# A hybrid attention and short-convolution decoder step: stores of the last rows on SP's queue, later requests for two row tiles, and a scratch of their own for the squares

## The chip, the cores and the metric

The kernel runs on one core of a Trainium2 chip. The core has five engines that run their own instruction lists: TensorE (PE) multiplies matrices, VectorE (DVE) and ScalarE (ACT) work on elements, GpSimd (POOL) and SyncE (SP) mostly issue DMAs here, and all meet only through semaphores. DMAs issued by SP use the hardware queue, those issued by POOL the software queue. The metric is the device time of one execution in microseconds, the median of several.

## The reference

One decoder layer is applied to 1024 prompt rows and to 32 sample rows (8 sequences of 4) of width 1024. What matters for the change is how it begins and how it ends:

```python
shift, scale, gate = jnp.split(c @ ada_w + ada_b, 3, axis=-1)
h = rmsnorm(x, norm_g) * (1 + scale[:, None, :]) + shift[:, None, :]
...                                   # u = h @ w_in, attention over blocks, short convolution
xp = merge_output(xp, gate, o_attn, y_conv, z, w_out[l])
y_prompt = rmsnorm(xp, final_g)
y_sample = rmsnorm(xs, final_g)
```

`ada_w` is 1024 x 3072; the kernel multiplies its first 2048 columns (shift and scale) at the start. `w_in` is wide; its 816 columns for keys, values and gates are projected first. Everything between (the rest of `w_in`, compression, three kinds of attention, `w_out`) is untouched by the change.

## The kernel before, in words

The work runs in stages, each behind the one before on TensorE. In the first, the **modulation**, SP loads eight 1 MB slices of `ada_w` into `adaw` (line 507) and PE multiplies each with the conditioning columns (line 995); semaphore `ada_mm` counts the slices, and slices four to seven may only be requested when slice k - 3 has been multiplied. DVE and ACT copy the sums to `adar`, PE turns them (line 1003), and DVE forms the columns `scA` and `scB`.

In the second, the **key and value projection**, nine row tiles pass in the order s = 0 (the 32 sample rows) and s = 1 to 8 (128 prompt rows each). For each tile POOL requests the rows into one of two buffers `xb` (line 745; tile s waits until tile s - 2 has been transposed, semaphore `x_t`). ACT squares the rows with a running sum (`squares_in`, line 1419; the squares themselves are thrown away, before into `h32`) and takes a root; DVE scales the rows (`normed`, line 1705, semaphore `x_n`); PE transposes them (`transpose_x`, line 960); DVE modulates the transposed tile into `h32` (line 1747); ACT copies it rounded into `hhi` (`hi`, line 1426); DVE keeps the remainder in `hlo` (line 1757, semaphore `h_lo`). Then `kv(s)` on PE multiplies in two column halves c = 0 and c = 1 of 384 and 432 columns, eight steps k with three products each (lines 985 to 987), and ACT moves the sums out (`kv_evac`, line 1432). The weights of a half are split in the same way: raw in `wkr[c]`, rounded by ACT into `wkh[c]` (lines 1446 and 1453), remainder by DVE into `wkl[c]` (lines 1713 and 1760). Tile 0 is multiplied from the raw weights alone (`kv_sample`, line 970).

The order on each engine is written out by hand. SP: small tables, `wkr[0]`, the eight slices, `wkr[1]` (line 509), then a 3 MB store of 2048 pieces of 1536 bytes from the 16-partition tile `rows` to a table in DRAM (`rowd`, shown as `bias_rows`, line 512), whose landing it awaits before the first weights of the next stage (line 516). ACT: `hi(0)`, `hi(1)`, `wkh[1]`, then per tile `squares_in(s)`, `hi(s)` and the two moves of tile s - 1. PE: `kv_sample`, then per tile c = 0, the transposes of tile s + 1, c = 1. DVE: per tile `normed`, modulation, remainder; `wkl[1]` behind the remainder of tile 1. POOL requests tiles 2 and 3 as soon as their buffers are free, which is during the modulation, and before tile 5 it requests ten small tables (`page_table`, lines 739 and 741).

In the last stage PE multiplies eight prompt tiles with `w_out` (line 1385) and then the sample rows (line 1402). DVE and ACT normalise each tile into `yo`; POOL stores each prompt tile when `y_out` has counted it (line 929); the sample rows, four blocks of 32 x 256, are stored by SP (line 719) and POOL (line 932), two each, and each engine waits for its own landings. ACT's squares of the sample rows also go through `yo`, so they wait for the last prompt tile's store. When an engine's list is done it runs a `DRAIN` and the engines meet; those instructions carry line 86.

Of the kernel before, what the change touches and what calls it, by code (L numbers as in the profile page):

```python
# [12 lines left out]
ACT = mybir.ActivationFunctionType  # L13
# [5 lines left out]
P = 128  # L19
D = 1024  # L20
# [37 lines left out]
def build(nc: "bass.Bass", x_prompt, x_sample, cache_k_cmp, cache_v_cmp, cache_k_slc, cache_v_slc, cache_k_win,  # L58
# [10 lines left out]
    def sb(name, shape, dt=F32, cx=None):  # L69
        return (cx or ctx).enter_context(nc.sbuf_tensor(name, shape, dt))  # L70

    def sem(name):
        return ctx.enter_context(nc.semaphore(name))
# [12 lines left out]
    with ctx:  # L86
# [62 lines left out]
        adar = sb("adar", [9, 2 * D], cx=cS)  # L149
        cS.close()  # L150
        wkl.append(sb("wkl1", [P, KC, KV1], F32R, c0))
        c0.close()

        c2 = ExitStack()
# [132 lines left out]
        for j in (10, 11, 12, 13, 14, 15):  # L287
# [53 lines left out]
        wo_ld = list(zip(xp_ld + q_ld, [384, 384, 64, 64] + [128] * 4))  # L341
        mr_ld = [sem(f"mr_ld{i}") for i in range(2)]
        xf_ld = [sem(f"xf_ld{i}") for i in range(2)]
        c6_ld, wo_hi, wo_lo, m_hi, m_lo, y_mm, y_ev, y_sum, y_act, y_ms, y_out, y_st = (
            sem(n) for n in "c6_ld wo_hi wo_lo m_hi m_lo y_mm y_ev y_sum y_act y_ms y_out y_st".split())

        def early(pq):

# [130 lines left out]
        def tokens_at(s):  # L479

            return slice(S, TOK) if s == 0 else slice((s - 1) * P, s * P)
# [13 lines left out]
        def _(sp):  # L495
# [8 lines left out]
            for k in range(KC):  # L504
                if k >= 4:
                    sp.wait_ge(ada_mm, k - 3)
                sp.dma_start(adaw[k][:, :], ada3[:, k, 0:2 * D]).then_inc(adaw_ld[k % 4], 16)
            sp.wait_ge(wk_ld, 16)
            sp.dma_start(wkr[1][:, :, :], w3[:, :, O_KV + KV0:O_H]).then_inc(wk_ld, 16)
            sp.wait_ge(tb_ev, 1)  # L510
            rv = rows[:, :]
            sp.dma_start(rowd, bass.AP(rv.tensor, rv.offset, [list(rv.ap[0]), [0, P], [1, XW]])).then_inc(row_st, 16)
# [170 lines left out]
            def load_x(tt):  # L683
                n = rows_of(tt)
                if tt >= 2:
                    sp.wait_ge(y_sum, tt - 1)
                sp.dma_start(xf[tt % 2][0:n, :], xp[:, tt, :] if tt < NTT - 1 else xs).then_inc(xf_ld[tt % 2], 16)
# [25 lines left out]
            for tt in range(2, NTT):  # L713
                load_mix(tt)
                if tt < NTT - 1:
                    load_x(tt)
            sp.wait_ge(y_out, NTT)
            for g in range(2):
                sp.dma_start(ysf[:, 256 * g:256 * g + 256], yo[32 * g:32 * g + 32, 0:256]).then_inc(mix5_st, 16)
            sp.wait_ge(mix5_st, 48)  # L720


        def wr_count(j, kind):
# [4 lines left out]
        def _(po):  # L728
# [6 lines left out]
            for s in range(NTT):  # L735
                if s == 5:

                    for T in range(2):
                        po.dma_start(pgc[:, T:T + 1], flat(page_table, 64 * T, [(1, 64), (0, 2), (1, 1)])).then_inc(idx_ld, 16)
                    for b in range(NB):  # L740
                        po.dma_start(pgs[:, b:b + 1], flat(page_table, NPT * b, [(1, NPT), (0, 8), (1, 1)])).then_inc(idx_ld, 16)
                    po.iota(pidx[:, :], [[0, 2]], base=0, channel_multiplier=1).then_inc(idx_a, 1)
                if s >= 2:
                    po.wait_ge(x_t, s - 1)
                po.dma_start(xb[s % 2][0:rows_of(tile_at(s)), :], xp[:, s - 1, :] if s else xs).then_inc(x_ld[s % 2], 16)
# [178 lines left out]
                po.wait_ge(vg_ld[q], 32)  # L924
            for q in range(3):
                po.wait_ge(kg_ld[q], (48, 48, 32)[q])
            for tt in range(NTT - 1):
                po.wait_ge(y_out, tt + 1)
                po.dma_start(y_prompt[0, tt * P:tt * P + P, :], yo[:, :]).then_inc(y_st, 16)
            po.wait_ge(y_out, NTT)  # L930
            for g in range(2, 4):
                po.dma_start(ysf[:, 256 * g:256 * g + 256], yo[32 * g:32 * g + 32, 0:256]).then_inc(y_st, 16)
            po.wait_ge(y_st, 16 * (NTT + 1))


        @block.tensor
        def _(pe):
# [35 lines left out]
            def kv(s):  # L973
                pe.wait_ge(h_hi, s + 1)
                pe.wait_ge(h_lo, s + 1)
                for c in range(2):
                    m = 2 * s + c
                    pe.wait_ge(wk_hi, c + 1)
                    pe.wait_ge(wk_lo, c + 1)
                    if m >= 4:  # L980
                        pe.wait_ge(kv_ev, m - 3)
                    out = PS[:, KVB[m % 4], 0:(KV0, KV1)[c]]
                    for k in range(KC):
                        a, b = hhi[:, k, tokens_at(s)], hlo[:, k, tokens_at(s)]
                        pe.matmul(out, a, wkh[c][:, k, :], start=(k == 0), stop=False)  # L985
                        pe.matmul(out, a, wkl[c][:, k, :], start=False, stop=False)  # L986
                        ins = pe.matmul(out, b, wkh[c][:, k, :], start=False, stop=(k == KC - 1))  # L987
                    ins.then_inc(kv_mm, 1)
                    if c == 0 and s + 1 < NTT:
                        transpose_x(s + 1)  # L990

            for k in range(KC):
                pe.wait_ge(adaw_ld[k % 4], 16 * (k // 4 + 1))
# [418 lines left out]
        def _(act):  # L1412
            def squares_in(s):
                n = rows_of(tile_at(s))
                act.wait_ge(x_ld[s % 2], 16 * (s // 2 + 1))
                if s >= 2:
                    act.wait_ge(h_lo, s)
                    act.wait_ge(h_hi, s)
                act.activation(h32[0:n, :, :].rearrange("p a b -> p (a b)"), xb[s % 2][0:n, :], ACT.Square,
                               accum_out=ssq[0:n, s:s + 1]).then_inc(x_act, 1)  # L1420
                act.wait_ge(x_ms, s + 1)
                act.activation(rms[0:n, s:s + 1], ms[0:n, s:s + 1], ACT.Sqrt).then_inc(x_act, 1)

# [23 lines left out]
            act.wait_ge(ada_mm, KC)  # L1447
            for c in range(2):
                act.activation(adar[:, 512 * c:512 * c + 512], PS[32 * c:32 * c + 9, 1, :], ACT.Copy).then_inc(ada_ev, 1)
            hi(0)  # L1450
            hi(1)
            act.wait_ge(wk_ld, 32)
            act.activation(wkh[1][:, :, :], wkr[1][:, :, :], ACT.Copy).then_inc(wk_hi, 1)
            sample_evac()
            for s in range(2, NTT):
                squares_in(s)
                hi(s)
                kv_evac(s - 1, 0)
                kv_evac(s - 1, 1)

# [217 lines left out]
                    mix_high(tt + 1, (0, 1) if tt else (1,))  # L1678
                squares(tt)
            act.wait_ge(y_sum, NTT)  # L1680
            act.wait_ge(y_st, 16 * (NTT - 1))
            act.activation(yo[:, 0:256], yf[:, 0:256], ACT.Square, accum_out=s6[:, 0:1]).then_inc(y_act, 1)
            act.wait_ge(y_ms, NTT)
            act.activation(s6[:, 2:3], s6[:, 1:2], ACT.Sqrt).then_inc(y_act, 1)
# [3 lines left out]
        def _(dve):  # L1688
# [34 lines left out]
            for tt in range(NTT):  # L1723
                if tt == 8:
# [7 lines left out]
                        ins = dve.tensor_scalar(idxq[:, :, q], idxc[:, :], 4, q, ALU.mult, ALU.add)  # L1732
                    ins.then_inc(idx_b, 1)
                    dve.scalar_tensor_tensor(idxs[:, :], pgs[:, :], 8, ext(bass.AP(pidx[:, 1:2].tensor, pidx[:, 1:2].offset, [list(pidx[:, 1:2].ap[0])]), (0, NB)), ALU.mult, ALU.add).then_inc(idx_b, 1)
                if tt > 1:
                    normed(tt)
                dve.wait_ge(x_t, tt + 1)
                bank = 3 + 2 * (tt % 2)
# [14 lines left out]
                if tt:  # L1753
                    for t in (0, 1) if tt == 1 else (tt,):
                        dve.wait_ge(h_ev, t + 1)
                        dve.wait_ge(h_hi, t + 1)
                        dve.tensor_tensor(hlo[:, :, tokens_at(t)], h32[:, :, :] if t else h32s[:, :, :], f32(hhi[:, :, tokens_at(t)]), ALU.subtract).then_inc(h_lo, 1)
                if tt == 1:
                    dve.wait_ge(wk_hi, 2)
                    dve.tensor_tensor(wkl[1][:, :, :], wkr[1][:, :, :], f32(wkh[1][:, :, :]), ALU.subtract).then_inc(wk_lo, 1)  # L1760

# [439 lines left out]
```

## Time and profile before

| what | us |
|---|---|
| runs of the kernel before: lowest, median, highest | 1589.58, 1590.25, 1592.62 |
| the profiled execution's own time | 1592.07 |
| its span, first to last instruction | 1590.3 |
| PE busy | 1507.1 (95%) |
| DVE, ACT, POOL busy | 716.4, 599.1, 203.0 |

Line numbers such as L1023 are lines of the kernel. "PEld" is TensorE's weight load, "PEclk" the share of full clock that TensorE was granted, "q" behind an engine's name its instruction sequencer. Times of an instruction are counted from the span's start. A wait that ends with "<-issue" is one for which the profile names no releaser. The profiled execution took 1.8 us more than the median of the other runs.

### The profile page before, as it was taken

To read this page: it belongs to the slowest core of one execution; us is meant where nothing else is said; L and a number is where in the kernel's file an instruction comes from. 1 tells how busy PE (TensorE), PEld (TensorE's weight loads), DVE (VectorE), ACT (ScalarE), POOL (GpSimd) and SP (SyncE) were. 2 spreads that over 40 slices of the span, in tenths; PEclk is the share of its full clock that TensorE was granted. 3 is DMA by queue.
4 is the path that set the end of the run, shared out by engine and by line. 5 is a ranking of instruction groups with operands and counts; after the bars stand their busy time and mean duration, and the time that the engine had idled before them with its cause. 6 is when DMAs were issued, how large, how long until landed. Compare 5 with 4: busy or idle time off the path is not lost.

```text
span 1590.3 us, 25396 instructions
## 1 busy us (share of the span) xinstructions
PE 1507.1 (95%) x10002; PEld 1303.5 (82%) x10002; DVE 716.4 (45%) x1786; ACT 599.1 (38%) x1229; POOL 203.0 (13%) x381
## 2 busy tenths in 40 slices
PE   4899999999999999998989999999999999999996
PEld 1889999999999999987777777777777766788884
DVE  2542231322132231227667677676677654733321
ACT  2332111211111111126566676666666655621110
POOL 1100000010110100021021131131131141000000
PEclk8999999999999999999999999999999999999998
DMA  9815433244323423239330120010010039853320
GB/s 354 123 43 163 109 101 94 68 110 101 110 81 113 134 70 83 54 121 314 117 100 27 31 81 28 27 54 28 28 54 28 21 116 337 264 160 106 101 65 17
DMA packets 169030, 164.60 MB, mean 104 GB/s; under 512 B 52780, under 2 KB 150252, under 8 KB 163728
## 3 DMA queue, kind: packets, MB, share of 16 engines
q1 hardware_dynamic: 154896, 96.67, 22.8%
q0 software_dynamic: 14016, 66.32, 12.2%
q8 instruction: 80, 1.31, 0.3%
q14 instruction: 38, 0.31, 0.1%
HBM read 131.27 MB, written 35.83 MB: 105 GB/s over the span
## 4 chain that ended last, share of the span: by engine, by line
PE 85%; DVE 5%; ACT 2%; issue 2%; DMA 2%; SPq 2%; POOL 0%; DVEq 0%; ACTq 0%
PE PS L1023 35%; PE PS L1385 11%; PE PS L1189 9%; PE PS L1157 7%; PE PS L1135 5%; PE PS L1136 3%; PE PS L1075 2%; PE PS L1238 2%; PE PS L985 2%; PE PS L986 1%; PE PS L987 1%; DMA adaw<-in_ada_w 1%; PE PS L1342 1%; SPq L534 1%; PE PS L1402 1%
## 5 line engine op out<-in xcount | busy, mean ns | idle before, releaser
L1023 PE MATMUL PS<-hhi,wh 128*128 128x352 f32 x1152 | 250.6, 326 | 0.6 <-ACT kvt L1432 0.6
L1023 PE MATMUL PS<-hhi,wl 128*128 128x352 f32 x1152 | 248.3, 323 | 0.0
L1023 PE MATMUL PS<-hlo,wh 128*128 128x352 f32 x1152 | 248.0, 323 | 0.0
L1554 ACT ACTIVATE pr<-PS,nm 128x640 f32<-128x640 f32 (+7 forms) x256 | 179.7, 704 | 77.7 <-DVE nm L1896 73.7
L1023 PEld LDWEIGHTS PS<-hhi,wh 128*128 128x128 f32 x1152 | 195.5, 189 | 4.5 <-issue 3.0
L1023 PEld LDWEIGHTS PS<-hhi,wl 128*128 128x128 f32 x1152 | 197.8, 188 | 0.0
L1023 PEld LDWEIGHTS PS<-hlo,wh 128*128 128x128 f32 x1152 | 195.6, 188 | 0.0
L1574 ACT ACTIVATE ptt<-PS 128x512 f32<-128x512 f32 x222 | 128.0, 596 | 71.5 <-PE PS L1157 71.2
L1157 PE MATMUL PS<-ident,pr 128*128 128x128 f32 x1056 | 147.3, 274 | 0.0
L1189 PE MATMUL PS<-ptt,kvt 128*64 128x256 f32 x1056 | 135.6, 388 | 1.1 <-DVE ptt L1936 0.7
L1895 DVE TENSOR_REDUCE nm<-PS 128x1 f32<-128x384 f32 (+5 forms) x192 | 105.8, 551 | 65.2 <-PE PS L1136 64.3
L1767 DVE TENSOR_TENSOR wl<-wr,wh 128x1024 fp32r<-128x1024 f32 x48 | 58.5, 1219 | 166.6 <-ACT wh L1466 166.0
L1157 PEld LDWEIGHTS PS<-ident,pr 128*128 128x128 f32 x1056 | 122.6, 141 | 9.3 <-issue 1.2
L1466 ACT ACTIVATE wh<-wr 128x1024 fp32r<-128x1024 f32 x48 | 50.6, 1054 | 184.9 <-PE PS L1023 153.5
L1189 PEld LDWEIGHTS PS<-ptt,kvt 128*64 128x64 f32 x1056 | 67.4, 136 | 42.3 <-issue 15.6
L1896 DVE CUSTOM_DVE_ANT_0 PS<-PS,near,nm 128x256 f32<-128x256 f32 x192 | 94.6, 493 | 6.8
L1135 PE MATMUL PS<-ksh,qb 128*128 128x384 f32 (+3 forms) x192 | 76.6, 400 | 13.8 <-ACT pr L1554 12.9
L1385 PE MATMUL PS<-woh,mh 128*128 128x512 f32 x256 | 79.4, 391 | 0.0
L1135 PE MATMUL PS<-kwh,qb 128*128 128x384 f32 (+3 forms) x192 | 74.2, 388 | 5.4 <-ACT pr L1554 5.4
L1385 PE MATMUL PS<-wol,mh 128*128 128x512 f32 x256 | 79.1, 390 | 0.0
L1385 PE MATMUL PS<-woh,ml 128*128 128x512 f32 x256 | 78.8, 389 | 0.0
L1075 PE MATMUL PS<-xt,w 128*128 128x273 f32 x256 | 72.3, 406 | 5.8 <-ACT xt L1531 3.3
(316 smaller groups left out, 2226.7 us busy)
## 6 DMA issues: line engine op xcount, KB each, us to landing
wr<-in_w_in SPq DMA_DIRECT2D x32, 512.0 KB, 6.1
adaw<-in_ada_w SPq DMA_DIRECT2D x8, 1024.0 KB, 12.3
wr<-in_w_in SPq DMA_DIRECT2D x32, 256.0 KB, 3.8
qb<-q_stacked SPq DMA_DIRECT2D x32, 256.0 KB, 3.1
mr<-mixed SPq DMA_DIRECT2D x16, 512.0 KB, 3.9
mixed<-ych POOLq DMA_DIRECT2D x8, 528.0 KB, 3.4
z_attn_silu<-zab POOLq DMA_DIRECT2D x8, 528.0 KB, 3.1
xb<-in_x_prompt POOLq DMA_DIRECT2D x8, 512.0 KB, 8.5
```

Source lines behind the costliest of these rows:

```text
L1023: ins = pe.matmul(PS[:, bank + c, 0:CH], a[kind % 2][:, k, :], b[:, k, c * CH:(c + 1) * CH], start=(k == 0 and b is hhi and a is wh), stop ...
L1075: ins = pe.matmul(PS[:, 4 + g, 0:CB], w1[c][:, m, :], xt[m // 4 % 2][:, m % 4, g, :], start=(m == 0), stop=(m == 31))
L1135: pe.matmul(PS[:, b0 + c, x:x + m], q, kh[:, g, a:a + m], start=True, stop=False)
L1157: ins = pe.transpose(PS[:, turn_bank(c), h * P:(h + 1) * P], src, ident[:, :])
L1189: ins = pe.matmul(PS[64 * g:64 * g + 64, 6, a:a + 2 * P], v, pt[tc % NPT5][:, 2 * g:2 * g + 2, :].rearrange("p j c -> p (j c)"), start=fir ...
L1385: ins = pe.matmul(PS[0:n, b0 + c, :], a[:, k, 0:n], b[k][:, 512 * c:512 * c + 512], start=(k == 0 and a is mh and b is woh), stop=(k == 15 ...
L1466: act.activation(wh[kind % 2][:, :, :], wr[kind % 2][:, :, :], ACT.Copy).then_inc(w_hi, 1)
L1554: act.activation(pr[r][:, h, 0:k], score_cols(b0, w), ACT.Exp, scale=-1.0, bias=nm[:, r, h:h + 1], accum_out=rsum[:, r, h:h + 1]).then_inc ...
L1574: act.activation(pt[tc % NPT5][:, :, :], PS[:, turn_bank(c), :].rearrange("p (h c) -> p h c", h=4), ACT.Copy).then_inc(pt_act, 1)
L1767: dve.tensor_tensor(wl[kind % 2][:, :, :], wr[kind % 2][:, :, :], f32(wh[kind % 2][:, :, :]), ALU.subtract).then_inc(w_lo, 1)
L1895: link(dve.tensor_reduce(low, cols[:, 0:far], AX.X, ALU.min))
L1896: dve.tensor_tensor_reduce(cols[:, far:k], cols[:, far:k], near[:, head_of(u, h), 2 * P - (k - far):2 * P], 1.0, low if far else 3.0e38, A ...
```

## The change

It has seven parts. On SP, `wkr[1]` is requested without a wait, and the store of `rows` then waits until `wkr[1]` has landed. On POOL, row tiles 2 and 3 are requested only when all eight slices have been multiplied. On ACT, the squares get their own scratch `sq`, `wkh[1]` is rounded ahead of `hi(0)`, and `squares_in` runs one tile ahead, behind `hi(s)` of the tile before. On DVE, `normed(2)` is pulled ahead of `wkl[1]`. On PE, the transposes of tile s + 1 move from behind half c = 0 into its step k = 5. At the end, the last prompt tile and all four blocks of the sample rows are stored by SP under a new semaphore `yl_st`; POOL's list ends with the seventh prompt tile. ACT's squares of the sample rows wait for `yl_st` instead of `y_st`.

```diff
+        sq = sb("sq", [P, D], cx=c0)
...
-            sp.wait_ge(wk_ld, 16)
             sp.dma_start(wkr[1][:, :, :], w3[:, :, O_KV + KV0:O_H]).then_inc(wk_ld, 16)
+            sp.wait_ge(wk_ld, 32)
             sp.wait_ge(tb_ev, 1)
...
+            sp.wait_ge(y_out, NTT - 1)
+            sp.dma_start(y_prompt[0, S - P:S, :], yo[:, :]).then_inc(yl_st, 16)
             sp.wait_ge(y_out, NTT)
-            for g in range(2):
-                sp.dma_start(ysf[:, 256 * g:256 * g + 256], yo[32 * g:32 * g + 32, 0:256]).then_inc(mix5_st, 16)
-            sp.wait_ge(mix5_st, 48)
+            for g in range(4):
+                sp.dma_start(ysf[:, 256 * g:256 * g + 256], yo[32 * g:32 * g + 32, 0:256]).then_inc(yl_st, 16)
+            sp.wait_ge(yl_st, 80)
...
+                if s == 2:
+                    po.wait_ge(ada_mm, KC)
                 if s >= 2:
                     po.wait_ge(x_t, s - 1)
...
-            for tt in range(NTT - 1):
+            for tt in range(NTT - 2):
                 po.wait_ge(y_out, tt + 1)
                 po.dma_start(y_prompt[0, tt * P:tt * P + P, :], yo[:, :]).then_inc(y_st, 16)
-            po.wait_ge(y_out, NTT)
-            for g in range(2, 4):
-                po.dma_start(ysf[:, 256 * g:256 * g + 256], yo[32 * g:32 * g + 32, 0:256]).then_inc(y_st, 16)
-            po.wait_ge(y_st, 16 * (NTT + 1))
+            po.wait_ge(y_st, 16 * (NTT - 2))
...
                     for k in range(KC):
+                        if c == 0 and k == 5 and s + 1 < NTT:
+                            transpose_x(s + 1)
...
                     ins.then_inc(kv_mm, 1)
-                    if c == 0 and s + 1 < NTT:
-                        transpose_x(s + 1)
...
-                if s >= 2:
-                    act.wait_ge(h_lo, s)
-                    act.wait_ge(h_hi, s)
-                act.activation(h32[0:n, :, :].rearrange("p a b -> p (a b)"), xb[s % 2][0:n, :], ACT.Square,
-                               accum_out=ssq[0:n, s:s + 1]).then_inc(x_act, 1)
+                act.activation(sq[0:n, :], xb[s % 2][0:n, :], ACT.Square, accum_out=ssq[0:n, s:s + 1]).then_inc(x_act, 1)
...
+            act.wait_ge(wk_ld, 32)
+            act.activation(wkh[1][:, :, :], wkr[1][:, :, :], ACT.Copy).then_inc(wk_hi, 1)
             hi(0)
             hi(1)
-            act.wait_ge(wk_ld, 32)
-            act.activation(wkh[1][:, :, :], wkr[1][:, :, :], ACT.Copy).then_inc(wk_hi, 1)
+            squares_in(2)
             sample_evac()
             for s in range(2, NTT):
-                squares_in(s)
                 hi(s)
+                if s + 1 < NTT:
+                    squares_in(s + 1)
                 kv_evac(s - 1, 0)
                 kv_evac(s - 1, 1)
...
-            act.wait_ge(y_st, 16 * (NTT - 1))
+            act.wait_ge(yl_st, 16)
...
-                if tt > 1:
+                if tt > 2:
                     normed(tt)
...
                 if tt == 1:
+                    normed(2)
                     dve.wait_ge(wk_hi, 2)
```

## Rows read from the trace of the kernel before

**Rows 1.** The chain in order of time, 0 to 170 us: start us, us, what
```profile
25.31 9.52 DMA adaw<-in_ada_w
...
45.54 2.98 ACT wkh L1453
48.55 3.76 DVE wkl L1760
...
70.07 0.48 issue
...
75.01 0.87 PE PS L960 x8
```

**Rows 2.** Groups of PE, 30 to 134 us: count, busy us, mean ns, idle before
```profile
L985 PE MATMUL PS<-wkh,hhi 128*128 128x384 f32 x64 | 22.3, 348 | 3.4 <-issue 3.4
L960 PE MATMUL PS<-ident,xb 128*128 128x128 f32 x56 | 7.3, 273 | 1.4 <-DVE xb L1705 1.4
```

**Rows 3.** Timeline of DVE, 64 to 92 us: start us, us, instruction
```profile
69.22 1.23 DVE L1757 TENSOR_TENSOR hlo<-h,hhi 128x1024 fp32r<-128x1024 f32 x1 [1.22 <-ACT hhi L1426]
...
72.33 0.75 DVE L1705 TENSOR_SCALAR xb<-xb,rstd 128x1024 f32<-128x1024 f32 x1
```

**Rows 4.** Timeline of all engines, 1577 to 1591 us
```profile
1577.48 0.81 SPq L719 DMA_DIRECT2D out_y_sample<-yo  x2
1577.74 1.03 POOL L932 DMA_DIRECT2D out_y_sample<-yo  x2 [10.86 <-DVE yo L2133]
```

**Rows 5.** Groups of line 86, the end of the program, all engines: duration ns, start us
```profile
L86 ACTq DRAIN  x1: 233/233/233, 1576.5 to 1576.5; - x1
...
L86 SPq DRAIN  x1: 13/13/13, 1580.0 to 1580.0; - x1
...
L86 POOLq DRAIN  x1: 9868/9868/9868, 1580.2 to 1580.2; - x1
```

**Rows 6.** Timeline of POOL, 0 to 200 us
```profile
24.58 0.54 POOL L745 DMA_DIRECT2D xb<-in_x_prompt  x1 [20.01 <-PE PS L960]
27.43 0.53 POOL L745 DMA_DIRECT2D xb<-in_x_prompt  x1 [2.32 <-PE PS L960]
55.03 0.53 POOL L745 DMA_DIRECT2D xb<-in_x_prompt  x1 [27.08 <-PE PS L960]
```

**Rows 7.** Windows, core 0: busy us (count) by engine, PEclk, DMA share, GB/s
```profile
32.00:34.00 2.00, 0.96 (x8) 0.00 (x0) 0.00 (x0) 0.00 (x0) 0.00 (x0) 0.50 1.00 405
...
52.00:54.00 2.00, 0.65 (x5) 0.36 (x4) 1.28 (x4) 0.20 (x1) 0.00 (x0) 1.00 0.87 99
...
58.00:60.00 2.00, 1.51 (x9) 1.11 (x7) 1.23 (x1) 1.49 (x4) 2.00 (x5) 1.00 0.88 101
...
68.00:70.00 2.00, 2.00 (x11) 1.62 (x9) 0.78 (x1) 1.44 (x2) 0.00 (x0) 1.00 0.86 275
```

**Rows 8.** Instructions of tile xb: landing of its nine loads
```profile
DMA to landing us min/median/max: 3.7/7.7/15.3
```

**Rows 9.** Timeline of SP, 0 to 140 us
```profile
25.68 0.45 SPq L509 DMA_DIRECT2D wkr<-in_w_in  x1
26.18 4.81 SPq L512 DMA_DIRECT2D bias_rows<-rows  x1
```

**Rows 10.** DMA issues: count, KB each, median us from issue to landing
```profile
bias_rows<-rows SPq DMA_DIRECT2D x1, 3072.0 KB, 42.9
...
wkr<-in_w_in SPq DMA_DIRECT2D x1, 1728.0 KB, 15.1
```

**Rows 11.** Waits, all engines, 745 to 758 us: in total, times, longest
```profile
PE PS L1075 <- ACT xt L1531: 3.3, 1, 3.3
```

**Rows 12.** Windows, the stretch behind that wait
```profile
754.00:757.40 3.40, 3.40 (x11) 2.69 (x10) 2.19 (x4) 0.75 (x2) 1.30 (x2) 0.50 0.77 209
```

**Rows 13.** Timeline of POOL, 1500 to 1591 us
```profile
1546.79 0.53 POOL L929 DMA_DIRECT2D out_y_prompt<-yo  x1 [21.29 <-DVE yo L2124]
```

**Rows 14.** Instructions of out_y_sample: landing of its four stores
```profile
DMA to landing us min/median/max: 1.5/1.8/1.9
```

More of the change, by code:

```diff
@@ L343, in build @@
         xf_ld = [sem(f"xf_ld{i}") for i in range(2)]
-        c6_ld, wo_hi, wo_lo, m_hi, m_lo, y_mm, y_ev, y_sum, y_act, y_ms, y_out, y_st = (
-            sem(n) for n in "c6_ld wo_hi wo_lo m_hi m_lo y_mm y_ev y_sum y_act y_ms y_out y_st".split())
+        c6_ld, wo_hi, wo_lo, m_hi, m_lo, y_mm, y_ev, y_sum, y_act, y_ms, y_out, y_st, yl_st = (
+            sem(n) for n in "c6_ld wo_hi wo_lo m_hi m_lo y_mm y_ev y_sum y_act y_ms y_out y_st yl_st".split())
         def early(pq):
```

## The prediction

> **What bounds the kernel now.** The page's busy times, in the table above, put PE at 95% of the span, so what is saved elsewhere counts only where PE waits for it. The change touches two such places, so I read the chain at both ends and then each engine's timeline there.
>
> At the start, the chain stands on the load of the last modulation slice until 34.83 [rows 1]. It then runs through `scA`, `scB` and the first tiles, `wkh[1]` on ACT and `wkl[1]` on DVE, which ends at 52.3 [rows 1]. PE has no work for 1.4 us there, until the rows of tile 2 are scaled; and it idles 3.4 us in all before the first products of tiles 2 to 8, seven times 0.48 [rows 2]. The profile calls these "issue", but the remainder `hlo` of tile 3 ends at 70.45 [rows 3] and the wait of 0.48 that starts at 70.07 ends at 70.55 [rows 1]: PE waits for `h_lo`, which in turn follows the transposes.
>
> At the end, the last store is issued by 1578.8 [rows 4], yet the span is 1590.3. The groups of the closing line show why: each engine drains when its own list is done, ACT at 1576.5, SP at 1580.0 for 0.013 us, but POOL's drain begins at 1580.2 and takes 9.87 us [rows 5]. Nothing else runs in it.
>
> **The change, part by part.** *Slices (a).* Tiles 2 and 3 are requested at 24.58 and 27.43 [rows 6], while slices are still arriving. Together they are 1.05 MB, which at the 405 GB/s of that stretch [rows 7] is 2.6 us of DMA time in front of the last slice. The second tile, by the median landing of 7.7 us [rows 8], ends just behind it, so I take 2.5; bounds 1.3 (one tile only) and 2.6. **-2.5.**
>
> *Second weights (b).* `wkr[1]` was issued at 25.68 [rows 9] and took 15.1 [rows 10], landing at 40.8. Without its wait it is issued no earlier, since that wait was for weights that had long landed. It now starts 2.5 earlier, but shares the DMA engines with the same 2.6 us of row tiles, so it lands near 40. ACT rounds it (2.98 us, [rows 1]) ahead of `hi(0)` and `hi(1)`. It ends near 43, while DVE has tile 1 modulated near 42 (about 44.5 before, when ACT goes on to it, less 2.5), so the remainder of tile 1 comes some 0.7 later than its inputs allow. Bounds: 0 (landed by 39) and 3.0 (the whole rounding). **+0.7.**
>
> *First tile (c).* Squaring and scaling tile 2 now precede `wkl[1]`, and its transposes stand in step 5, so `wkl[1]` (3.76 us, [rows 1]) runs beside the first half's 4.5 us of products. The idle 1.4 goes; bounds 0 and -1.4. **-1.4.** What is late next is `wkl[1]` itself, which then ends about when the half does.
>
> *Steady tiles (d).* Half c = 0 takes 70.55 to 75.01, 24 products of 0.186 [rows 1]. Transposing behind step 4 instead of behind step 7 is nine products, 1.7 us, earlier; modulation and remainder follow by the same 1.7, more than the 0.48 they were late. All seven waits go: **-3.4**; bounds 0 and -3.4. The own scratch `sq` costs nothing: same square, same length, and only the wait for `h_lo` on ACT goes. `squares_in` now holds up the two moves of tile s - 1, but the banks they free are wanted a tile later, some 10 us.
>
> *Store of `rows` (e).* Here the change leaves a wait standing that becomes the bound. The store was issued at 26.18 and landed 42.9 later, at 69.1 [rows 9, 10], most of it in a stretch of about 100 GB/s [rows 7]. Tile 4 was requested at 55.03 [rows 6]; in 58 to 60 the traffic is 101 GB/s, what it was in 52 to 54 before the request, and only in 68 to 70 does it rise to 275 [rows 7]. The longest landing of a row tile, 15.3 [rows 8], fits tile 4 alone: 55.03 + 15.3 = 70.3. So a row tile got nothing while the store ran. The store queued behind `wkr[1]` before; now it is issued when `wkr[1]` has landed, near 40, and its end stays near 69. Requesting tile 4 about 5 us sooner, as earlier transposes do, then gains nothing: it lands at 70.3 give or take 1 and is scaled, as before, by 72.33 + 0.75 = 73.1 [rows 3]. PE wants it earlier than before: 75.01 [rows 1], less 2.5 (a), plus 0.7 (b), less 1.4 (c), less two waits of 0.48, less 1.7 for the new place, is 69.1. It stalls 4.0; bounds 0 (tile 4 gets through) and 5.0. While it stalls nothing else on PE can run, since the list is in order. A PE wait of 3.3 [rows 11] was followed by 3.4 us at a granted clock of 0.50, the lower of its two levels, 1.2 GHz [rows 12], which costs half of it, 1.7; the idle 1.4 at 52 to 54 left it at 1.00 [rows 7]. The stall is nearer to the first, so I add 1.7; bounds 0 and 1.7. **+5.7.** SP itself awaits the store before it requests the next stage's weights, but those are used only behind the last of the nine tiles, five tiles later, so that costs nothing.
>
> The Trainium skill (DMA: Bandwidth & Descriptors, section Queues, rings and completion order) says that a DMA engine goes round its queues packet by packet, some 9 to 17 descriptors in each and 64 at most. By that rule tile 4 would get turns in the middle of the store and (e) would be nil, a sum of -15.8 in place of -10.1; for this store the trace shows no such turn from 58 to 60.
>
> *Stores at the end (f).* POOL's list now ends with the store of the seventh prompt tile, issued at 1546.79 before [rows 13], over 30 us ahead of the end. Its drain of 9.87 then lies beside PE's work. SP issues four blocks in place of two: 0.81 for two [rows 4], 1.65 for four, so the last is issued near 1578.7, lands 1.9 later [rows 14] at 1580.6, and after SP's branch, drain and the meeting of the engines (0.5, as from SP's landing to its drain and from POOL's drain to the end) the program ends at 1581.1 instead of 1590.3: **-9.2**; bounds -9.9 (all of the drain) and +0.8 (none, and two issues more). The last prompt tile's store goes out while PE is in the sample rows; ACT's next use of `yo` comes behind those, so its landing is hidden.
>
> The sum: -2.5 + 0.7 - 1.4 - 3.4 + 5.7 = -0.9 at the start, -9.2 at the end, **-10.1**. Against the profiled execution that is 1592.07 - 10.1 = 1582.0; it stands 1.8 above the median of the runs, 1590.25, so I forecast 1580.1 for the median. 0.2%, about what can be told from no change, is 3.2 us.
>
> **Rivals.** *B, tile 4 gets through.* If the DMA engines take turns between the two queues, (e) is nil: -6.6 - 9.2 = -15.8, 1574.4. For it: tiles 2 and 3 did pass beside the slices of SP's queue, and the request comes 5 us earlier in the store than it did. Against: the flat 101 GB/s and the landing of 15.3 [rows 7, 8]. Between A, the forecast, and B lies a stall that leaves the clock alone, 1578.4.
>
> *C, the end does not move.* POOL's drain would be awaited behind the last store wherever that is issued: -0.9 + 0.8, 1590.1. For it: only one such drain is in the trace. Against: the drains of ACT and SP each begin as their own list ends, 3.5 us apart [rows 5]. The Trainium skill (DMA: Bandwidth & Descriptors, section Issuing engines are not separate DMA queues) holds that the choice of the issuing engine saves issue time alone, since all use the same DMA engines. By it this part would bring nothing, as in C; the trace shows a cost on POOL that the rule does not count.
>
> *D, slower: tile 2 is caught behind the store.* It is requested near 34.4 (the last slice at 32.3 and its products), and by the median landing of 7.7 it is there at 42.1, while the store may start moving near 40.5. If its transfer has not begun by then it waits for the store's end, as tile 4 did, lands near 70.3 and is scaled near 73.1. PE would stand at tile 2's transposes until then, where it was past `wkl[1]` at 52.3 before: +20.8. With the clock's 1.7, (d) and (f): 20.8 + 1.7 - 3.4 - 9.2 = +9.9, 1600.2. It decides at a delay of about 6 us from request to first byte. Against: `wkr[1]`, which uses the DMA engines until 40, must land entirely before the store is even issued, and tile 2 competes with it alone.
>
> **The numbers.** A 0.58, B 0.27, C 0.09, D 0.06. A's own range is 1576.5 to 1583 from the bounds of (b), (e) and the clock; with B it becomes 1573.2 to 1583.0, which leaves C and D out. Faster by over 0.2% holds in A and B, 0.85; C is within 0.2%, 0.09; D is slower, 0.06.
>
> **What would show it.** Right: POOL's drain near 1540 and the last instruction about 3.6 us behind `yo`'s last write; the chain's first DMA piece ending near 32.3; no "issue" of 0.48 before the first products of tiles 5 to 8; one PE wait of about 4 us on `xb` at the transposes of tile 4, with a landing of about 20 us in `xb`'s group and a stretch at 0.50 behind it. Wrong: no wait there (B), a drain of 9.9 us at the end (C), a wait of 20 us at tile 2 (D), or a new PE wait for `wkl[1]` between the halves of tile 1.

## The result and the profile after

The changed kernel takes **1577.27 us** (median of 5 runs, 1571.92 to 1579.31) beside 1589.68 us for the kernel before in the same session: a ratio of **0.9915**, interval 0.9898 to 0.9933, or 12.4 us less. The forecast was 1580.1 in a range of 1573.2 to 1583.0, so the median lies inside and 2.8 us below it. The execution profiled below took 1578.75 us, with a span of 1577.0.

**The end.** First the groups of the program's closing line (duration in ns, start in us), which answer to [rows 5]:

```profile
L86 POOLq DRAIN  x1: 9623/9623/9623, 1546.1 to 1546.1; - x1
...
L86 SPq DRAIN  x1: 13/13/13, 1576.7 to 1576.7; - x1
```

POOL's drain is still there and nearly as long, but it starts at 1546.1, while PE still has some 26 us to go, and is over by 1555.7. What closes the program now is SP's drain of 0.013 us. The timeline of all engines over the last microseconds, against [rows 4]:

```profile
1573.15 0.48 DVE L2134 SCALAR_TENSOR_TENSOR yo<-yf,s,final 128x256 f32<-128x256 f32 x1
1573.66 1.74 SPq L722 DMA_DIRECT2D out_y_sample<-yo  x4
```

The last write of `yo` ends at 1573.63 and the span at 1577.0: 3.4 us, where it was 1590.3 - 1577.45 = 12.8 before. The end gives 9.5 us.

**The start.** The chain of waits in order of time, 20 to 100 us (start us, us, what), against [rows 1]:

```profile
25.30 8.28 DMA adaw<-in_ada_w
...
49.77 18.77 DMA xb<-in_x_prompt
68.57 1.16 ACT sq L1418 x2
70.37 0.76 DVE xb L1705
71.18 1.97 PE PS L962 x8
82.85 0.87 PE PS L962 x8
92.69 0.87 PE PS L962 x8
```

The last slice lands at 33.58 (34.83 before). Tile 4 is requested at 49.77 and lands at 68.54, its squares and its scaling follow, and PE gets to its transposes at 71.18. The waits of PE from 30 to 140 us (in total, times, longest) put a price on that:

```profile
PE PS L962 <- DVE xb L1705: 2.8, 1, 2.8
...
PE PS L989 <- issue: 0.2, 1, 0.2
```

The first line is the new wait of step (e). The second stands ahead of the first product of tile 1, at 45.48; of the seven waits ahead of tiles 2 to 8 [rows 2] none is left. At the end of the chain shown, the transposes of tiles 5 and 6 start 9.84 us apart, where it was 10.57 before.

The windows of the same stretch (start and end, length, busy us and count of PE, PEld, DVE, ACT and POOL, granted clock, share of the DMA engines, GB/s), against [rows 7]:

```profile
42.00:44.00 2.00, 2.00 (x31) 1.67 (x27) 1.54 (x5) 0.76 (x1) 0.00 (x0) 0.52 0.88 99
58.00:60.00 2.00, 2.00 (x17) 1.97 (x16) 0.53 (x2) 0.00 (x0) 0.27 (x1) 1.00 0.87 93
64.00:66.00 2.00, 2.00 (x12) 1.92 (x11) 0.56 (x1) 0.00 (x0) 0.00 (x0) 1.00 0.93 195
66.00:68.00 2.00, 2.00 (x13) 2.00 (x12) 0.00 (x0) 0.00 (x0) 0.00 (x0) 1.00 1.01 256
68.00:70.00 2.00, 0.37 (x3) 0.05 (x1) 0.15 (x1) 1.21 (x3) 0.00 (x0) 1.00 0.85 96
72.00:74.00 2.00, 2.00 (x10) 2.00 (x9) 0.81 (x3) 0.00 (x0) 0.54 (x1) 0.50 0.30 110
```

Read the last column downwards. The store of `rows` runs at about 100 GB/s from 42 on, tile 4's request at 49.77 changes nothing, and at 64 the traffic doubles: tile 4 moves. In 68 to 70 it is back at 96, so the store is not over: its landings come from 70.78 to 75.04. That contradicts the forecast, which let tile 4 in at the store's end. In 68 to 70 PE is busy for 0.37 us of 2, and in 72 to 74 its granted clock is 0.50, the 1.2 GHz level.

The loads and stores of the stretch (count, KB each, median us from issue to landing), against [rows 10]:

```profile
bias_rows<-rows SPq DMA_DIRECT2D x1, 3072.0 KB, 37.1
wkr<-in_w_in SPq DMA_DIRECT2D x1, 1728.0 KB, 12.3
```

`wkr[1]`, issued at 25.67, lands at 37.97, not near 40. The store is issued then and lands 37.1 later. Where the next stage begins on PE (its first products behind the nine tiles) sums the start up:

```profile
129.09 0.75 PE L1025 MATMUL PS<-hhi,wh 128*128 128x352 f32 x3 [0.62 <-ACT kvt L1430]
```

The same row of the kernel before stands at 133.20: 4.1 us at the start. 4.1 and 9.5 are more than the 13.3 us between the two spans; from 133.20 to `yo`'s last write it was 1444.25 before and is 1444.54 now, from 129.09, work that the change doesn't touch.

### The profile page after: what moved, and what is told of

The parts are those of the page before. It is cut to its first block, busy times and chain, and to the rows that moved or that the text cites. A ratio compares the mean times of both kernels' runs of the same rounds, so it can differ in the third digit from the quotient of the medians.

```text
span 1577.0 us, 25391 instructions
## 1 busy us (share of the span) xinstructions
PE 1507.9 (96%) x10002; PEld 1305.8 (83%) x10002; DVE 716.4 (45%) x1786; ACT 599.4 (38%) x1229; POOL 202.0 (13%) x378
## 4 chain that ended last, share of the span: by engine, by line
PE 86%; DVE 5%; DMA 3%; SPq 2%; issue 2%; ACT 2%; POOL 0%; DVEq 0%; ACTq 0%
PE PS L1025 36%; PE PS L1387 11%; PE PS L1191 9%; PE PS L1159 7%; PE PS L1137 5%; PE PS L1138 3%; PE PS L1077 2%; PE PS L1240 2%; DMA adaw<-in_ada_w 1%; DMA xb<-in_x_prompt 1%; PE PS L1344 1%; PE PS L989 1%; PE PS L990 1%; PE PS L991 1%; SPq L535 1%
## 5 line engine op out<-in xcount | busy, mean ns | idle before, releaser
L1077 PE MATMUL PS<-xt,w 128*128 128x273 f32 x256 | 71.2, 400 | 4.6 <-DVE xt L1853 2.5
```

The source lines that it names most:

```text
L1077: ins = pe.matmul(PS[:, 4 + g, 0:CB], w1[c][:, m, :], xt[m // 4 % 2][:, m % 4, g, :], start=(m == 0), stop=(m == 31))
```

## The experiments

Ten kernels ran. "The next stage" below is the start of the row just shown. It is a sharper measure of the start than the time: from there to the end the work is unchanged, and in the nine profiled runs with POOL's drain hidden it took between 1442.8 and 1448.6 us. Each is a single trace, though, and the three traces whose start is the same (the changed kernel, experiments 2 and 3) put it at 129.09, 127.14 and 127.67, so a difference of 2 us tells little.

**1 and 2: each part alone.** The first is the kernel before with the end of the changed one, the second the changed kernel with the end of the one before. The hunks that were moved are those of the change that name `y_out`, `y_st` or `yl_st`, in the lists of SP, POOL and ACT.

> The kernel before with only the change at the end (last prompt tile and all four sample blocks stored by SP, POOL's list ending with the seventh prompt tile). Theory (POOL's closing drain of 9.6 to 9.9 us runs as soon as POOL's own list is done, so it moves beside PE's work): POOL's drain begins near 1560 or earlier, SP's drain of 0.013 us is the last of the closing line, yo's last write stands 3.3 us ahead of the span's end instead of 12.8, and the time falls by 9.2 to 9.5 us against the kernel before. Rival (the drain is awaited behind the last store wherever that is issued; only issue time counts): no fall, two issues more, 0 to +0.8 us.

> The changed kernel with the end of the kernel before (two sample blocks by SP, the last prompt tile and two sample blocks by POOL). Theory (the parts at the start and at the end are separate and add up): a fall of 3 to 4 us against the kernel before, all of it ahead of 130 us, and POOL's drain of 9.9 us last again. Rival (the start's gain is lost downstream, or the whole gain is the end's): within 1 us of the kernel before.

The end alone: 1580.25 us beside 1589.88, 9.6 us less, ratio 0.9944 (0.9926 to 0.9962). The start alone: 1585.97, 3.9 us less, ratio 0.9975 (0.9958 to 0.9992). Together 13.5, against 12.4 for the whole change, each with an interval of some 3 us either way: within that the parts add up, and the end is some 70% of the gain. The closing groups of the end alone:

```profile
L86 POOLq DRAIN  x1: 9623/9623/9623, 1546.9 to 1546.9; - x1
...
L86 SPq DRAIN  x1: 13/13/13, 1577.6 to 1577.6; - x1
```

and of the start alone, where POOL's drain is last again:

```profile
L86 SPq DRAIN  x1: 13/13/13, 1575.8 to 1575.8; - x1
L86 POOLq DRAIN  x1: 9868/9868/9868, 1576.0 to 1576.0; - x1
```

The start alone also shows the clock in another light. PE has the same wait there (waits of PE, 30 to 140 us):

```profile
PE PS L963 <- DVE xb L1706: 2.8, 1, 2.8
```

but the windows behind it stay at full clock:

```profile
70.00:72.00 2.00, 1.14 (x10) 1.15 (x11) 0.78 (x3) 0.61 (x2) 0.00 (x0) 1.00 0.75 87
72.00:74.00 2.00, 2.00 (x13) 1.97 (x12) 2.00 (x7) 0.00 (x0) 0.55 (x1) 1.00 0.81 276
```

Its next stage starts at 127.14, 1.95 us ahead of the changed kernel's, with the same start.

**3: POOL's list ends late again.** The fourth sample block goes back to POOL.

```diff
-            for g in range(4):
+            for g in range(3):
                 sp.dma_start(ysf[:, 256 * g:256 * g + 256], yo[32 * g:32 * g + 32, 0:256]).then_inc(yl_st, 16)
-            sp.wait_ge(yl_st, 80)
+            sp.wait_ge(yl_st, 64)
...
-            po.wait_ge(y_st, 16 * (NTT - 2))
+            po.wait_ge(y_out, NTT)
+            po.dma_start(ysf[:, 768:1024], yo[96:128, 0:256]).then_inc(y_st, 16)
+            po.wait_ge(y_st, 16 * (NTT - 1))
```

> The changed kernel, but POOL stores the fourth of the four sample blocks. Theory (one store in POOL's queue behind the end brings back the whole closing drain): 9 to 9.9 us more than the changed kernel, so within 1 us of what the change gained at the end is lost, and POOL's drain of 9.6 to 9.9 us begins behind 1574. Rival (the gain at the end came from the number of stores or from the last prompt tile's place): one issue less on SP, 0 to -0.4 us against the changed kernel.

1584.39 us, ratio 0.9971 (0.9954 to 0.9988), against 0.9915 for the changed kernel: 0.56% of 1590, 8.9 us give or take 4, is lost again for one store of 32 KB in POOL's queue. The closing groups:

```profile
L86 POOLq DRAIN  x1: 9705/9705/9705, 1569.3 to 1569.3; - x1
L86 SPq DRAIN  x1: 13/13/13, 1569.6 to 1569.6; - x1
```

The last write of `yo` ends at 1566.92, 12.3 us ahead of the span's end, where it was 3.4 in the changed kernel. The drain runs from the end of POOL's own list. Rival C, by which it follows the last store wherever that is issued, falls with experiments 1 and 3.

**4: the store after tile 4.** Is the store what holds tile 4 up, and until when?

```diff
             sp.wait_ge(wk_ld, 32)
+            sp.wait_ge(x_ld[0], 48)
             sp.wait_ge(tb_ev, 1)
```

> The changed kernel with one wait more on SP: the store of rows is issued when row tile 4 has landed. Theory A (a row tile has to let pass only the pieces that were queued ahead of it when it was requested, some 14 us of the store): tile 4 lands about 4 us after its request, near 54; the store moves from about 55 to 86; tile 5, requested near 59.5, lands near 74, ahead of its use at 78. PE's wait of 2.8 us and the stretch at 0.50 behind it go, 4.6 us less than the changed kernel, some 17 less than the kernel before. Rival B (a row tile waits until the store ends): tile 5 lands at 86 to 88, PE waits 8 to 10 us at its transposes, and the time is 5 to 7 us above the changed kernel. Rival C (turns by packet; the store was not the cause): tile 4 lands late again, no change.

1572.82 us, ratio 0.9898 (0.988 to 0.9916): 17.1 us below the kernel before, as theory A has it; the next stage starts at 125.16, 3.9 us ahead of the changed kernel's. The windows show tile 4 moving at once in 50 to 52, and the flat stretch now behind it:

```profile
50.00:52.00 2.00, 2.00 (x12) 1.92 (x11) 2.00 (x7) 0.00 (x0) 2.00 (x5) 1.00 0.83 256
58.00:60.00 2.00, 2.00 (x14) 2.00 (x13) 1.57 (x5) 0.00 (x0) 0.61 (x1) 1.00 0.89 103
72.00:74.00 2.00, 2.00 (x12) 1.90 (x11) 1.23 (x1) 0.01 (x1) 0.00 (x0) 1.00 0.97 234
```

Tile 4 lands at 52.50. Tile 5 is the one behind the store now; its pieces of the chain:

```profile
58.70 17.36 DMA xb<-in_x_prompt
76.08 1.16 ACT sq L1419 x2
...
78.69 1.09 PE PS L963 x8
```

It lands at 76.06, ten us before the store does (86.32 to 86.82). So "until the store ends" is wrong. It is 2 us later than theory A's 74, and PE waits 1.5 us for it, which A had not expected.

**5: the store ahead of tiles 2 and 3,** the forecast's rival D made true.

```diff
-            sp.wait_ge(wk_ld, 32)
             sp.wait_ge(tb_ev, 1)
```

> The changed kernel without SP's wait for the second weights, so that the store of rows is queued right behind them, ahead of the requests of row tiles 2 and 3. Theory A (only the pieces queued ahead at the request, about 14 us of the store at most, less what is left of the weights): tile 2 lands between 45 and 52, not with the store's end; PE's wait at its transposes grows by 0 to 5 us. The store starts no sooner than the weights end. Tile 4, requested behind, lands about 14 us after its request, or at the store's end where that is sooner. Time 0 to 7 us above the changed kernel. Rival B (a row tile waits until the store ends, the forecast's case D): tile 2 lands near 70 and PE waits some 20 us there: 15 to 21 us above the changed kernel.

The chain of this run:

```profile
34.08 18.39 DMA xb<-in_x_prompt
52.49 1.16 ACT sq L1417 x2
...
55.10 1.97 PE PS L961 x8
```

Tile 2 lands at 52.47, not near 70, and PE waits 7.2 us for it, longer than theory A's 0 to 5. Tile 4, requested at 57.37, lands at 68.85 and nothing waits for it, so one wait takes the place of the other: the next stage starts at 132.61, 3.5 us later than in the changed kernel. The time is 1577.93, ratio 0.9922 (0.9901 to 0.9942), which the interval does not tell from the changed kernel. Rival D priced at +20.8 what costs some 7 us on PE.

**6 to 8: the store cut.** If a request waits for pieces that stand ahead of it, cutting the store should change nothing; if turns are taken between stores, it should help. 8 stores of 16 rows (shown), then 2 of 64 and 32 of 4 in the same way:

```diff
-            sp.dma_start(rowd, bass.AP(rv.tensor, rv.offset, [list(rv.ap[0]), [0, P], [1, XW]])).then_inc(row_st, 16)
+            for r in range(8):
+                sp.dma_start(rowd[:, 16 * r:16 * r + 16, :], bass.AP(rv.tensor, rv.offset, [list(rv.ap[0]), [0, 16], [1, XW]])).then_inc(row_st, 16)
...
-            sp.wait_ge(row_st, 16)
+            sp.wait_ge(row_st, 128)
```

> The changed kernel with the store of rows cut into eight stores of 16 rows each, all issued one after the other at the same place. Theory A (a row tile waits for the pieces that were queued ahead of it, whichever store they are of): tile 4 lands near 68 as before, PE waits 2.8 us at its transposes, time within 1 us of the changed kernel. Rival (DMA engines take turns between the queues at the end of each store, and the length of the one store was the trouble): tile 4 lands within 4 us of a store's end, near 54, PE's wait goes, 4.6 us less than the changed kernel.

1570.93 us, ratio 0.9869 (0.9842 to 0.9896): the lowest median of all, and a miss for theory A as it was put. POOL's timeline and the windows of the run with 8 stores:

```profile
48.60 0.53 POOL L751 DMA_DIRECT2D xb<-in_x_prompt  x1 [12.86 <-PE PS L963]
58.43 0.61 POOL L751 DMA_DIRECT2D xb<-in_x_prompt  x1 [3.11 <-PE PS L963]
```

```profile
52.00:54.00 2.00, 2.00 (x12) 1.90 (x11) 1.29 (x2) 1.58 (x4) 2.00 (x5) 1.00 0.88 105
54.00:56.00 2.00, 2.00 (x13) 1.97 (x12) 0.92 (x2) 1.02 (x2) 1.20 (x3) 1.00 0.96 280
```

Tile 4 moves at 54 instead of 64, lands at 57.70 and no wait of PE on a row tile is left; the next stage starts at 123.12, 6.0 us ahead of the changed kernel's. But the rival isn't quite right either: the store that was moving at the request landed by 51.48, and a whole further one (to 55.77) went before the tile, which so landed well behind the expected 54. Two more cuts were to tell what the unit is.

> The changed kernel with the store of rows cut into two stores of 64 rows (64 pieces for each of the 16 DMA engines, in place of 128). Tile 4's request comes some 41 pieces into the first. Theory A2 (a row tile waits for up to about 64 pieces of the hardware queue, whatever store they are of): tile 4's pieces begin some 52 to 64 pieces behind the request, near 63 to 65, as with the one store; PE waits 2 to 3 us at its transposes. Theory E1 (it waits for the end of the store in progress): its pieces begin near 54, no wait of PE. Theory E2 (the store in progress and the one behind it, which is what the eight stores showed for both tiles): its pieces begin near 68 at the end of the second, PE waits 4 to 7 us.

> The changed kernel with the store of rows cut into 32 stores of 4 rows (4 pieces for each DMA engine). Theory E2 (a row tile waits for the rest of the store in progress and for the one behind it): tile 4's pieces begin 1 to 2 us behind where its request first reaches the DMA engines, some 3 us behind the request, and it lands near 53; no wait of PE at tile 4 or 5. Theory A2 (a fixed number of pieces): near 63 to 65, PE waits 2 to 3 us. Time by E2: as with eight stores, 1569 to 1573, since no wait of PE on a row tile was left there; by A2 that of the changed kernel, 1576 to 1579. A cost of the cutting itself, if the pieces of short stores move slower, would show as a store that lasts longer than the 31 to 34 us of the one store; nothing waits for it before 100.

With 2 stores the wait of PE is back (waits, 30 to 140 us), in a single run of 1573.7 us, which has no interval:

```profile
PE PS L963 <- DVE xb L1706: 2.9, 1, 2.9
```

With 32 stores tile 4 is requested at 49.03 and lands at 54.78, the traffic rising in 52 to 54, and PE waits for no row tile:

```profile
50.00:52.00 2.00, 2.00 (x12) 1.93 (x11) 1.41 (x5) 0.55 (x1) 2.00 (x5) 1.00 0.85 100
52.00:54.00 2.00, 2.00 (x12) 1.91 (x11) 1.29 (x2) 1.58 (x4) 2.00 (x5) 1.00 0.90 292
```

Its time is 1572.38, ratio 0.9883 (0.9867 to 0.99), and the store takes no longer for being cut: its pieces move from 38.4 to 73.2, 34.8 us, against 40.2 to 74.4 as one store. Tile 4 lands 1.8 us behind E2's 53.

The next table is counted in the DMA records of the traces, in pieces of 1536 bytes per DMA engine (the store has 128 in all). "Begun" is how many had begun to move when the row tile was requested; "issued" how many more belonged to stores that SP had finished issuing when POOL's request ended, and had not begun; "passed" how many of them began before the tile's eleventh packet did.

```
kernel                 stores  tile  begun  issued  passed before the tile
before                  1       4     76.1    51.9   48.0 (the store's end)
changed                 1       4     41.7    86.3   59.9
transposes back (9)     1       4     45.9    82.1   59.8
no wait on POOL (10)    1       4     39.0    89.0   59.6
store late (4)          1       5     19.6   108.4   54.4
store late (4)          1       6     58.9    69.1   38.4
store early (5)         1       2      0.0   128.0   62.7
two stores              2       4     39.4    88.6   59.7
eight stores            8       4     41.1    22.9   22.5
eight stores            8       5     78.0    34.0   33.0
32 stores              32       4     43.0    13.0   12.7
32 stores              32       5     68.8    19.2   18.0
```

SP is done with the issue of one long store in 0.67 us; the issues of short ones spread over most of the time that the store takes. SP's issues in the changed kernel and with 8 and 32 stores (start us, us from the first issue to the end of the last, what):

```profile
37.97 0.67 SPq L513 DMA_DIRECT2D bias_rows<-rows  x1
37.61 23.49 SPq L514 DMA_DIRECT2D bias_rows<-rows  x8
37.53 31.92 SPq L514 DMA_DIRECT2D bias_rows<-rows  x32
```

With 8 and 32 stores a row tile lets pass what SP had issued by its request, to within 1.2 pieces in all four rows. So theory A holds there as well: its expectation failed because it took all eight stores as queued when tile 4 is requested, where SP had issued four. By this count cutting the store helps because fewer pieces then stand ahead of the tile. With one or two stores the tile lets 54 to 63 pieces pass, 13.5 to 15.3 us, though more are issued, wherever in the store its request falls and across the border of the two stores. So a limit shows as well. Whether it is a count or a time can't be told, as the long stores all move at about the same speed, and one row falls short of it: tile 6 of experiment 4, requested while tile 5 was still waiting in the same queue, let 38 pass. Theory E2 fits the short stores about as well, if it is counted from the 1.2 us that a request takes with no store ahead of it (tile 4 in experiment 4), but not the two stores of 64 rows. What holds SP's issues back, and what sets the limit, no run here shows.

The Trainium skill (DMA: Bandwidth & Descriptors, section Queues, rings and completion order) says that a DMA engine drains a packet of typically 9 to 17 and at most 64 descriptors from one queue before it turns to the next. The count of the long stores lies just under its upper figure. No run here shows what a packet is, and a turn that began with the store would have let the changed kernel's tile in at 64 pieces, not at 102.

**9: the transposes back behind the first half.**

```diff
-                        if c == 0 and k == 5 and s + 1 < NTT:
-                            transpose_x(s + 1)
...
+                    if c == 0 and s + 1 < NTT:
+                        transpose_x(s + 1)
```

> The changed kernel with the transposes of the next tile back behind the first half of the products, as in the kernel before. Theory of step (d): the idle 0.4 to 0.5 us before the first products of tiles 4 to 8 returns, and the spacing of the tiles goes from 9.8 to 10.6 us, +3 to +5 us over the stage. On the store: by theory A (pieces queued ahead at the request) the request moves 1.7 us later and the landing with it, so PE's wait at tile 4 stays near 2.8; by rival B (the store's end) the landing stays near 68.5 and the wait shrinks to about 1.

The waits of PE, 30 to 140 us:

```profile
PE PS L987 <- issue: 3.6, 8, 0.5
...
PE PS L962 <- DVE xb L1705: 1.7, 1, 1.7
```

The idle time before the first products is back, in full, and from tile 4 on the tiles are 10.6 us apart. The time can't show it: 1577.33, ratio 0.9914 (0.9896 to 0.9933), against 0.9915 (0.9898 to 0.9933), and each interval is over 5 us wide. The next stage starts at 130.53, only 1.4 us behind the changed kernel's; but there the clock fell behind the wait on tile 4, and here it stays at 1.00. Against the start alone, where it stayed at 1.00 too, it is 3.4 us later, inside the expected +3 to +5, though the wait on tile 4 is shorter (1.7 for 2.8). One trace stands on each side. On the store the run tells nothing apart: the request moved by 0.7 us rather than 1.7.

**10: tiles 2 and 3 among the slices again.**

```diff
-                if s == 2:
-                    po.wait_ge(ada_mm, KC)
                 if s >= 2:
                     po.wait_ge(x_t, s - 1)
```

> The changed kernel without POOL's wait for the last modulation products before it requests row tiles 2 and 3. By the measured size of step (a): both tiles move between the slices again, the last slice lands near 34.8 in place of 33.6 and everything behind it comes 1.2 to 1.3 us later; by its forecast size 2.5. The second weights land as much later. Rival: row tiles that land sooner let tile 2's squares begin sooner, and the loss is made up before tile 4: 0. Tile 4's request is tied to the transposes of tile 2, so the wait of 2.8 on tile 4 stays, within 0.5.

The last slice lands at 33.98, not near the expected 34.8, and the wait on tile 4 stands (chain, then waits of PE):

```profile
24.96 9.02 DMA adaw<-in_ada_w
```

```profile
PE PS L960 <- DVE xb L1703: 3.0, 1, 3.0
```

1579.67 us, ratio 0.9922 (0.9897 to 0.9948): inconclusive as a time. As a landing it can be read with the other traces. The last slice lands at 34.83, 34.18 and 33.98 in the three kernels without POOL's wait for the modulation (before, the end alone, this one), and at 32.16 to 33.58, mean 32.8, in nine with it. Means of 34.3 and 32.8 make the wait worth 1.5 us; the pair of before and after alone gives 1.25.

## Why the prediction was right

The likeliest case came true in its two main marks: POOL's drain is hidden, and a new wait of PE on tile 4 takes back part of what the start gains. The sum was 2.3 us short of the measured 12.4. The end was right in cause and size. At the start (0.9 forecast, 4.1 in the profile) most sizes were off, (e) had the wrong reason, and it is partly luck that the errors did not add up to more.

- **(f), the end:** -9.2 forecast, -9.5 in the profile, -9.6 for the end alone. POOL's drain hides beside PE's work, and it comes back with one late store (experiment 3).
- **(a), the slices:** -2.5 forecast, -1.25 to -1.5 measured, at the edge of its bounds of 1.3 to 2.6 or outside them. The tile requests cost the slices less because their packets came late: in the trace of before the first starts at 28.4, 3.8 behind the request, and of the 256 packets of the two tiles 143 had begun by 33, when 13 packets of slices were left. 143/256 of the 2.6 us is 1.5. The step that failed is taking a whole landing time for the moment when the bytes stand in front.
- **(b), the second weights:** +0.7 forecast, nothing seen. It assumed that `wkr[1]` shares the DMA engines with tiles 2 and 3. These are requested at 35.85 and move from 37.1, as the weights land at 37.97. ACT has them rounded at 41.06, before DVE has tile 1 modulated at 43.20 (forecast: 43 and 42). The wait of 0.2 ahead of tile 1 is no such delay, since ACT stands idle for 1.87 us ahead of `hi(1)`.
- **(c), the first tile:** -1.4, and PE's wait there is gone from the list of waits.
- **(d), the steady tiles:** -3.4 forecast from seven idle times of 0.48. They went, but each tile became 10.57 - 9.84 = 0.73 us shorter, 5.1 for seven. The other 0.25 is the overlap of the products, which a stop breaks off. PE's timeline of the kernel before, at the wait ahead of tile 3's first product:

```profile
69.71 0.36 PE L987 MATMUL PS<-wkh,hlo 128*128 128x432 f32 x1
70.55 0.41 PE L985 MATMUL PS<-wkh,hhi 128*128 128x384 f32 x1 [0.48 <-issue]
70.80 0.34 PE L986 MATMUL PS<-wkl,hhi 128*128 128x384 f32 x1
```

  Running products start 0.20 (c = 1) or 0.18 (c = 0) apart and are 0.36 or 0.34 long. Here one starts 0.84 behind the last and the next 0.25 behind it, together 0.71 more.
- **(e), the store:** +5.7 forecast, a wait of 4.0 and 1.7 of clock. A wait stands exactly there, of 2.8. But its reason was wrong: "a row tile got nothing while the store ran" was read from the trace of before, where the 60 or so pieces that tile 4 must let pass happened to reach to the store's end (52 were left). In the changed kernel the tile lands 6.5 us before the store does. The store, which the forecast let end at 69, ends at 75: its first piece moves at 40.2 in place of 38.5, and tile 4's own 3.5 us now lie inside it. By the forecast's reason and the true end the tile would have landed near 76. The landing forecast at 70.3 came at 68.54 because two errors nearly cancelled, and that was luck: PE wanted the tile at 68.4 (forecast 69.1) and had it at 71.2 (73.1). Rival B, that the tile gets turns in the middle of the store, was half right. With 8 and 32 stores, where the wait is gone, the times 1570.93 and 1572.38 lie below its 1574.4.
- **The clock.** Behind a wait of 2.8 to 3.0 us on tile 4 the granted clock fell to 0.50 for 3.4 us in the changed kernel, and for as long in experiment 3 (windows):

```profile
70.00:72.00 2.00, 2.00 (x11) 2.00 (x10) 0.55 (x2) 0.00 (x0) 0.29 (x1) 0.55 0.85 208
72.00:74.00 2.00, 2.00 (x9) 2.00 (x8) 2.00 (x7) 0.00 (x0) 0.25 (x1) 0.60 0.81 205
```

It stayed at 1.00 in three others (experiments 2 and 10, and the kernel with two stores). Where it falls it costs 1.8, since the spacing from tile 4 to tile 5 in the changed kernel is 11.67 against 9.84; the 1.7 was a fair price for an event that came in two traces of five.

In all, the start gave 4.1 in the profile against 0.9 forecast: (d) brought 1.7 more, (e) cost 1.1 less, (b) 0.7 less, (a) brought 1.25 less, and the first low stretch of the clock was shorter, ending near 43.9 (the window from 42 to 44 above, at a mean of 0.52) where it ended near 47.4 before. That last the sum had not counted; the sample rows' products start 1.28 us earlier than before and the first product behind them 2.1 us earlier, so it is worth some 0.8. It goes with POOL's wait of step (a): the low stretch lasts 17.1 us in the three traces without that wait and 10.2 to 13.7 in the nine with it. Why, no run here shows.

## What to carry to other kernels

Look at each engine's closing drain, not only at its last store: where GpSimd's is as long as here (9.6 to 9.9 us), let its list end some 10 us ahead of the rest, and give the last stores to another engine. Whether it is as long where GpSimd issues no DMA, no run here shows. A long store of many small pieces in one queue holds back a load in another by 12 to 15 us here; cutting it into 8 to 32 stores (or moving it behind the load that is waited for) took all or half of PE's wait away. It cost nothing here, though SP was held by the issues of the short stores until 61 or 69, because SP has nothing else to request before the store has landed. The kernel with 8 stores ran at 0.9869 of before, with 0.9915 for the change as it was. When a long queue is in the way, ask how much of it is issued at the moment of the request. A flat traffic up to the end of a store doesn't show that the end is what is waited for; see it at two distances before building on it.

## What was not expected of the hardware

- A load requested in the middle of a long store started 54 to 63 pieces per engine later (38 in one row), whatever the border of stores in between, but after 13 to 33 where the stores were short: as many, to about one piece, as SP had issued by then (the table above).
- The eight short stores were not all issued at once: SP's issues spread over 23.5 us, from 37.61 to 61.1, while the one store of the same bytes took 0.67 us to issue.
- The clock behind equal waits of PE (2.8 to 3.0 us) fell in two profiled runs and not in three.
- POOL's drain took 9.6 us beside PE's work and 9.7 to 9.9 alone at the end.
